# Own-token scores of a gated linear attention layer: from one column half of TensorE's array to both

## The chip, the cores and the metric

The kernel runs on the eight cores of one Trainium2 chip. Each core computes 64 of the 512 tokens from start to end; no core talks to another. The metric is the device time in microseconds of the slowest core.

## What is computed

One decoder layer with two groups of heads in parallel, gated linear attention (4 heads) and HGRN2 (8 heads), both in the form

```
S_t = diag(exp(log_g_t)) S_{t-1} + k_t v_t^T ;  o_t = S_t^T (scale * q_t)
```

Around it: `h = rmsnorm(x)`, one input projection for queries, keys, values, decays and gates, a per-head norm of `o`, a SiLU gate, one output projection, the residual and a last norm. All data are float32. Without the recurrence, the weight of key token j for query token i is `sum_d q[i,d] k[j,d] exp(b[i,d] - b[j,d])` for j <= i, where b is the running sum of the log decays.

## The kernel before

Each core gets a window of 512 tokens in which its own 64 (`OWN`) come first and all earlier tokens follow, turned around. Weights stream from memory in 144 pieces of 512 KB through a ring of slots (`raw`), issued by SyncE (SP, L380), which waits for TensorE to have used what the slot held. All the work on an engine is in one order, written out by hand as positions in this stream (`at(...)`): projections of keys and decays (L425, L444), of own columns (L468), then `mix` (L573), values (L596) and the output projection (L638).

The heads go in three groups of four, g = 0, 1, 2. For each group `scores(g)` (L522) on TensorE makes the weights. Those for past tokens (L540) go to `far`. Those among the 64 own tokens can't be had by one product, as the exponents would overflow. They are built from six levels, `LEVELS` = 32, 16, 8, 4, 2, 1: at level s the tokens stand in blocks of 2s, and the second half of each block is scored against the first, with the decay measured from the middle. So each level of each head is a product of `lk` (128 features x 64 key tokens, the weights of the array) with `ex` (128 features x 32 query tokens, the moving side): L545, 24 products for a group. Four more of 64 x 64 (L548) give the diagonal. All of them write to PSUM partitions 0 to 63, so they use the columns 0 to 63 of the array. `near` is two PSUM banks (`own_banks`).

VectorE then gathers them in `own_scores` (L1105), in three parts of two levels: a masked copy for each level from PSUM into `own_att` [64 tokens, 4 heads x 64] under `masks` (L1115), and one for the diagonal under `eye_m` (L1117), each waiting for the one before it. ScalarE (L826) and VectorE (L1125) turn `own_att` and `far` into the two parts of `mixer`, which TensorE's `mix` reads.

GpSimd makes the masks at the very start (L399 to L412), in a temporary `mtmp`. The banks are shared: `turn` (L472), a pair of transposes of own columns, writes to `vb[1]`, which `near` also uses. Hence the waits `pe.wait_ge(t_read, len(turned))` in a score and `pe.wait_ge(own_ok, len(scored))` in a turn.

Of the kernel before, what the change touches and what calls it, by code (L numbers as in the profile page):

```python
# [19 lines left out]
ALU = mybir.AluOpType  # L20
ACT = mybir.ActivationFunctionType
# [5 lines left out]
P = 128  # L27
# [152 lines left out]
def hymba_kernel(nc, xs, ws, lrx, wup2, par_d, xo, fn, out):  # L180
    with ExitStack() as ctx:
        place = {}

        def sb(name, shape, dt=F32):
            place[name] = -(-nc.sbuf_base // 32) * 32
            return ctx.enter_context(nc.sbuf_tensor(name, shape, dt))

        def over(name, at, shape, dt=F32):
            return nc.alloc_sbuf_tensor_at(name, shape, dt, offset=at)
# [24 lines left out]
        q_t = sb("q_t", [P, GC])  # L214
        q_dec = sb("q_dec", [P, GC])
        b_own = sb("b_own", [P, HEADS, OWN])
        own_att = sb("own_att", [OWN, GC])
        gate = sb("gate", [P, 16, OWN])
        gx, ge = sb("gx", [P, GC]), sb("ge", [P, GC])
        mtmp = over("mtmp", place["ge"], [OWN, GC])  # L220
        masks = sb("masks", [OWN, NLV, HALF], U8)
        eye_m = sb("eye_m", [OWN, GC], U8)
        ident = sb("ident", [P, P])
        pairs = sb("pairs", [P, P])
        ones = sb("ones", [P, P])
# [40 lines left out]
        turn_banks = [vb[1]] * 6 + [kb[0]]  # L266
        z_banks = [ab[1], vb[0], ab[0], ab[1]]
        past_banks = [ab, ab, kb]
        own_banks = [vb, vb, [cb, tb]]


        par_in, lr_in, up_in, res_in, fn_in, out_done = (
# [116 lines left out]
        @block.gpsimd  # L389
        def _(pool):  # L390
            step = Steps(pool, p_step)
            step(pool.memset(ident[:, :], 0.0))
            step(pool.affine_select(out=ident[:, :], in_=ident[:, :], compare_op=ALU.not_equal, fill=1.0, base=0,
                                    pattern=[[-1, P]], channel_multiplier=1))
            for s in range(2):
                c = slice(s * OWN, (s + 1) * OWN)
                step(pool.tensor_tensor(pairs[:, c], ident[:, 0:OWN], ident[:, OWN:P], ALU.add))
            pool.sem_inc(consts, 1)
            for l, s in enumerate(LEVELS):  # L399
                m, nb = mtmp[:, 0:HALF], OWN // (2 * s)  # L400
                step(pool.memset(m, 1.0))
                step(pool.affine_select(out=m, in_=m, compare_op=ALU.is_ge, fill=0.0, base=0,
                                        pattern=[[0, HEADS], [-2 * s, nb], [0, s]], channel_multiplier=1))
                step(pool.affine_select(out=m, in_=m, compare_op=ALU.is_ge, fill=0.0, base=s - 1,
                                        pattern=[[0, HEADS], [2 * s, nb], [0, s]], channel_multiplier=-1))
                step(pool.tensor_copy(masks[:, l, :], m))
            step(pool.memset(mtmp[:, :], 0.0))
            step(pool.affine_select(out=mtmp[:, :], in_=mtmp[:, :], compare_op=ALU.not_equal, fill=1.0, base=0,
                                    pattern=[[0, HEADS], [-1, OWN]], channel_multiplier=1))
            step(pool.tensor_copy(eye_m[:, :], mtmp[:, :]))  # L410
            step(pool.memset(own_att[:, :], 0.0))
            pool.sem_inc(masks_ok, 1)  # L412
            pool.wait_ge(rs_ps, 1)
            step(pool.memset(lk[:, :, :], 0.0))
            pool.sem_inc(lk_zero, 1)

        @block.tensor
        def _(pe):
# [53 lines left out]
            def turn(g):  # L472

                pe.wait_ge(c_read, g + 1)
                pe.wait_ge(consts, 1)
                if g == 0:
                    pe.wait_ge(rs_col_ok, 1)
                else:
                    pe.wait_ge(t_read, g)
                if g == 6:  # L480
                    pe.wait_ge(k_read, 11)
                elif scored:
                    pe.wait_ge(own_ok, len(scored))
                turned.append(g)
                t = turn_banks[g][:, 0:GC].rearrange("p (s j t) -> p s j t", s=2, j=2)
                for j in range(2):
                    mm = pe.transpose(t[:, :, j, :], c_slots[g][:, j * P:(j + 1) * P], ident[:, :])
                mm.then_inc(t_ps, 1)
# [33 lines left out]
            def scores(g):  # L522

                far, near = past_banks[g], own_banks[g]
                pe.wait_ge(key_ok, 4 * g + 4)
                pe.wait_ge(pair_ok, g + 1)
                pe.wait_ge(t_read, len(turned))
                scored.append(g)
                if g == 0:
                    pe.wait_ge(g_ok, GLA_H)  # L530
                elif g == 1:
                    pe.wait_ge(a_ok, 1)
                else:
                    pe.wait_ge(k_read, 12)
                    pe.wait_ge(c_read, 7)
                for j in range(JT):
                    for h in range(HEADS):
                        to = far[j // 2][:, (j % 2) * GC + h * OWN:(j % 2) * GC + (h + 1) * OWN]
                        first = OWN if j == 0 else 0
                        pe.matmul(to[first:P, :], keys[:, h, j * P + first:(j + 1) * P],  # L540
                                  q_dec[:, h * OWN:(h + 1) * OWN], start=True, stop=True)
                for l in range(NLV):
                    for h in range(HEADS):
                        c = (l % 4) * HALF + h * OWN // 2
                        pe.matmul(near[l // 4][0:OWN, c:c + OWN // 2], lk[:, l, h * OWN:(h + 1) * OWN],  # L545
                                  ex[:, l, 1, h * OWN // 2:(h + 1) * OWN // 2], start=True, stop=True)
                for h in range(HEADS):
                    mm = pe.matmul(near[1][0:OWN, GC + h * OWN:GC + (h + 1) * OWN], keys[:, h, 0:OWN],  # L548
                                   q_t[:, h * OWN:(h + 1) * OWN], start=True, stop=True)
                mm.then_inc(score_ps, 1)  # L550

            def mix(i):
# [99 lines left out]
                for _ in range(WARM):  # L652
                    pe.matmul(vb[1][:, 0:P], ones[:, :], ones[:, :], start=True, stop=True)

            turned, scored = [], []
            todo = {}

            def at(n, f, *a):
# [37 lines left out]
        def _(act):  # L696
# [122 lines left out]
            def mixer_hi(g, js):  # L819
                far = past_banks[g]  # L820
                act.wait_ge(score_ps, g + 1)
                act.wait_ge(rs_col_ok, 1)
                for j in js:
                    if j == 0:
                        act.wait_ge(own_ok, g + 1)
                        act.activation(mixer[0:OWN, g, 0, 0, :], own_att[:, :], ACT.Copy, scale=rs_col[0:OWN, 0:1])  # L826
                        mm = act.activation(mixer[OWN:P, g, 0, 0, :], far[0][OWN:P, 0:GC], ACT.Copy,
                                            scale=rs_col[OWN:P, 0:1])
                        continue
                    mm = act.activation(mixer[:, g, j, 0, :], far[j // 2][:, (j % 2) * GC:(j % 2 + 1) * GC], ACT.Copy,  # L830
                                        scale=rs_col[:, j:j + 1])
                mm.then_inc(a_hi, 1)
# [83 lines left out]
        def _(dve):  # L916
# [188 lines left out]
            def own_scores(g, part):  # L1105
                near = own_banks[g]
                dve.wait_ge(score_ps, g + 1)
                if g == 0:
                    dve.wait_ge(masks_ok, 1)
                else:  # L1110
                    dve.wait_ge(a_ok, g)
                for l, s in levels(part):
                    _, to = halves(own_att[:, :], s)
                    c = (l % 4) * HALF
                    step(dve.copy_predicated(to, blocks(masks[:, l, :], s), blocks(near[l // 4][0:OWN, c:c + HALF], s)))  # L1115
                if part == PARTS - 1:
                    step(dve.copy_predicated(own_att[:, :], eye_m[:, :], near[1][0:OWN, GC:2 * GC]))  # L1117
                    dve.sem_inc(own_ok, 1)

            def mixer_lo(g, part, js):  # L1120
                far = past_banks[g]
                dve.wait_ge(a_hi, 2 * g + part + 1)

                def low(rows, j, src):
                    return dve.scalar_tensor_tensor(out=mixer[rows, g, j, 1, :], in0=src, scalar=rs_col[rows, j:j + 1],  # L1125
                                                    in1=mixer[rows, g, j, 0, :], op0=ALU.mult, op1=ALU.subtract)

                for j in js:
                    if j == 0:
                        low(slice(0, OWN), 0, own_att[:, :])  # L1130
                        mm = low(slice(OWN, P), 0, far[0][OWN:P, 0:GC])
                        continue
                    mm = low(slice(0, P), j, far[j // 2][:, (j % 2) * GC:(j % 2 + 1) * GC])
                if part == 1:
                    mm.then_inc(a_ok, 1)
# [162 lines left out]
```

## Time and profile before

| | us |
|---|---|
| median of 2 runs (374.15 and 377.07) | 375.61 |
| the profiled execution | 374.64 |
| its span, slowest core (core 7; all cores 369.3 to 372.9) | 372.9 |
| TensorE busy in it | 359.1 |
| VectorE busy | 169.0 |
| ScalarE busy | 129.5 |
| GpSimd busy | 17.0 |

The granted TensorE clock was 0.989 of full speed on that core. TensorE's matmuls (PE) and its weight loads (PEld) are two rows of the profile that overlap. An fp32 product leaves two records of each kind. Ends of matmuls are modelled, starts are read.

### The profile page before, as it was taken

How to read it: one execution, taken by the hardware profiler on the slowest of the kernel's cores; microseconds unless marked ns; L12 is line 12 of the kernel's file. 1: busy time of each engine (PE TensorE's matmuls, PEld its weight loads, DVE VectorE, ACT ScalarE, POOL GpSimd, SP SyncE). 2: the span in 40 equal slices, each digit the busy share in tenths (PEclk: the TensorE clock that was granted, in tenths of full speed). 3: DMA queues.
4: the chain of work that ended last, by engine and by line, in shares of the span. 5: the costliest groups of instructions: out<-in, count | busy, mean ns of one | idle time of the engine just before them, and what ended most of it. 6: DMA issues, size and time to landing. Idle time of an engine off the chain costs nothing.

```text
span 372.9 us, 5603 instructions; the slowest of 8 cores (369.3 to 372.9 us)
## 1 busy us (share of the span) xinstructions
PE 359.1 (96%) x2292; PEld 260.3 (70%) x2292; DVE 169.0 (45%) x311; ACT 129.5 (35%) x198; POOL 17.0 (5%) x37
## 2 busy tenths in 40 slices
PE   6999999999999999999999999999899999999982
PEld 6788885667678876778877778879777766666320
DVE  2899625568480565650672534771512311111112
ACT  2977302656250766540654353430200000001201
POOL 7900001000000000000000000000000000000000
PEclk9899999999999999999999999999999999999997
DMA  5999910497777276885578899996699476675972
GB/s 141 328 314 356 312 61 0 108 279 219 246 256 246 114 225 227 248 260 171 166 257 256 232 262 343 337 341 235 149 333 348 186 225 227 225 226 177 324 233 57
DMA packets 24729, 86.24 MB, mean 231 GB/s; under 512 B 2944, under 2 KB 3072, under 8 KB 24704
## 3 DMA queue, kind: packets, MB, share of 16 engines
q1 hardware_dynamic: 24624, 85.76, 72.8%
q8 instruction: 18, 0.29, 0.3%
q10 hardware_dynamic: 80, 0.13, 0.2%
q14 instruction: 7, 0.06, 0.1%
HBM read 85.35 MB, written 0.52 MB: 230 GB/s over the span
## 4 chain that ended last, share of the span: by engine, by line
PE 86%; DMA 6%; DVE 4%; ACT 2%; issue 0%; SPq 0%; DVEq 0%; ACTq 0%
PE kb L425 24%; PE ab L573 17%; PE cb L468 8%; PE vb L596 7%; PE tb L468 6%; DMA raw<-ws 6%; PE kb L444 5%; PE kb L638 4%; PE tb L444 3%; PE cb L444 3%; PE ab L540 2%; PE vb L545 2%; PE ab L495 1%; PE kb L540 1%; PE ab L519 1%; DVE r_lo L943 1%
## 5 line engine op out<-in xcount | busy, mean ns | idle before, releaser
L425 PE MATMUL kb<-h,w_split 128*128 128x512 f32 x384 | 92.0, 395 | 0.0
L425 PEld LDWEIGHTS kb<-h,w_split 128*128 128x128 f32 x384 | 70.8, 188 | 19.2 <-issue 4.6
L573 PE MATMUL ab<-mixer,r_hi 128*128 128x256 f32 (+1 forms) x256 | 65.7, 347 | 1.8 <-DVE mixer L1125 1.0
L573 PEld LDWEIGHTS ab<-mixer,r_hi 128*128 128x128 f32 x256 | 42.7, 189 | 13.6 <-issue 4.0
L573 PE MATMUL ab<-mixer,r_lo 128*128 128x256 f32 (+1 forms) x128 | 43.0, 336 | 0.0
L1141 DVE TENSOR_SCALAR mixed_in<-ab,par 128x512 f32<-128x512 f32 x16 | 12.0, 751 | 56.0 <-PE ab L573 56.0
L596 PE MATMUL vb<-raw,mixed_in 128*64 128x128 f32 (+1 forms) x384 | 32.9, 314 | 0.0
L947 DVE TENSOR_TENSOR w_split<-raw,w_split 128x1024 fp32r<-128x1024 f32 x24 | 29.4, 1224 | 6.8 <-ACT w_split L733 5.0
L638 PE MATMUL kb<-raw,mixed 128*64 128x512 f32 x128 | 29.3, 596 | 1.3 <-DMA raw<-ws 1.3
L468 PE MATMUL cb<-raw,h_own 128*64 128x256 f32 x256 | 30.2, 383 | 0.0
L596 PEld LDWEIGHTS vb<-raw,mixed_in 128*64 128x64 f32 x384 | 22.1, 136 | 10.1 <-issue 5.7
L733 ACT ACTIVATE w_split<-raw 128x1024 fp32r<-128x1024 f32 (+1 forms) x24 | 24.8, 1034 | 9.5 <-PE tb L444 7.7
L444 PE MATMUL kb<-h,w_split 128*128 128x512 f32 x96 | 24.6, 402 | 3.0 <-ACT w_split L713 2.6
L573 PEld LDWEIGHTS ab<-mixer,r_lo 128*128 128x128 f32 x128 | 24.3, 190 | 2.8
L468 PEld LDWEIGHTS cb<-raw,h_own 128*64 128x64 f32 x256 | 18.1, 137 | 10.8 <-issue 3.6
L444 PEld LDWEIGHTS kb<-h,w_split 128*128 128x128 f32 x96 | 18.3, 193 | 7.4 <-ACT w_split L713 2.8
L468 PE MATMUL tb<-raw,h_own 128*64 128x256 f32 x192 | 23.0, 384 | 0.0
L838 ACT ACTIVATE o_out<-vb 128x512 f32<-128x512 f32 x2 | 1.2, 598 | 57.0 <-PE vb L596 57.0
L638 PEld LDWEIGHTS kb<-raw,mixed 128*64 128x64 f32 x128 | 8.6, 137 | 17.3 <-issue 13.1
L468 PEld LDWEIGHTS tb<-raw,h_own 128*64 128x64 f32 x192 | 13.0, 137 | 8.4 <-issue 2.8
L726 ACT ACTIVATE r_hi<-raw 128x1024 fp32r<-128x1024 f32 x8 | 8.4, 1056 | 19.4 <-DMA raw<-xs 19.4
L933 DVE SCALAR_TENSOR_TENSOR h<-x_raw,par,h 128x512 fp32r<-128x512 f32 x16 | 12.0, 785 | 6.3 <-ACT h L715 6.3
(157 smaller groups left out, 366.4 us busy)
## 6 DMA issues: line engine op xcount, KB each, us to landing
raw<-ws SPq DMA_DIRECT2D x143, 512.0 KB, 7.3
raw<-xs SPq DMA_DIRECT2D x8, 512.0 KB, 14.6
x_raw<-xs SPq DMA_DIRECT2D x7, 512.0 KB, 15.1
x_raw<-xs SPq DMA_DIRECT2D x2, 256.0 KB, 6.6
raw<-ws SPq DMA_DIRECT2D x2, 256.0 KB, 7.4
x_res<-xo SPq DMA_DIRECT2D x2, 256.0 KB, 5.3
fnb<-fn SPq DMA_DIRECT2D x2, 256.0 KB, 6.1
out<-y_fin SPq DMA_DIRECT2D x3, 128.0 KB, 2.6
```

Of the source, the lines that this page charges most:

```text
L425: mm = pe.matmul(bank[:, :], a[:, s, cs], b[:, k, :], start=(k == 0 and j == 0), stop=(k == KT - 1 and j == 2))
L444: mm = pe.matmul(k_banks[h][:, :], a[:, s, c:c + P], b[:, k, :], start=(k == 0 and j == 0), stop=(k == KT - 1 and j == 2))
L468: mm = pe.matmul(c_banks[g % 2][rows, 0:256], h_own[:, k, :], raw[:, r, c:c + 256], start=(k == 0), stop=(k == KT - 1))
L540: pe.matmul(to[first:P, :], keys[:, h, j * P + first:(j + 1) * P], q_dec[:, h * OWN:(h + 1) * OWN], start=True, stop=True)
L573: mm = pe.matmul(to, r[:, j, bs], moving, start=(j == 0 and step == 0), stop=(j == JT - 1 and step == 2))
L596: mm = pe.matmul(v_banks[MIX[i][0]][rows, to + low * width:to + (low + 1) * width], mixed_in[:, i % 2, e, h * OWN:(h + 1) * OWN], raw[:, r ...
L638: mm = pe.matmul(out_banks[half][rows, :], mixed[:, b, :], raw[:, r, s * 512:(s + 1) * 512], start=(b == 0), stop=(b == 15))
L726: act.activation(r_hi[:, :, c], raw[:, r, :].rearrange("p (j c) -> p j c", j=JT), ACT.Copy).then_inc(hi_ok, 1)
L733: act.activation(w_hi[:, w % SPL, c], raw[:, r, c], ACT.Copy).then_inc(hi_ok, 1)
L933: mm = dve.scalar_tensor_tensor(out=h_lo[:, k, :], in0=src, scalar=par[:, k:k + 1], in1=h_hi[:, k, :], op0=ALU.mult, op1=ALU.subtract)
L947: dve.tensor_tensor(w_lo[:, w % SPL, :], raw[:, r, :], w_hi[:, w % SPL, :], ALU.subtract).then_inc(lo_ok, 1)
L1141: dve.tensor_scalar(mixed_in[:, i % 2, :, :], ab[i % 2][:, :].rearrange("p (b c) -> p b c", b=2), par[:, m:m + 1], None, ALU.mult).then_in ...
```

## The change

- `scores`: the products of heads 0 and 1 write to partitions 0 to 63, those of heads 2 and 3 to partitions 64 to 127, in turns, and all levels and the diagonal lie in one bank (6 x 64 + 128 columns).
- `own_scores` copies [128, 64] for a level and [128, 128] for the diagonal, and then moves the lower half to the columns of heads 2 and 3 by one plain copy.
- `masks` and `eye_m` are made for 128 partitions, one side after the other.
- A turn no longer waits for `own_ok`; a score waits for `t_read` only in the third group.

```diff
-        own_att = sb("own_att", [OWN, GC])
+        own_att = sb("own_att", [P, GC])
-        masks = sb("masks", [OWN, NLV, HALF], U8)
-        eye_m = sb("eye_m", [OWN, GC], U8)
+        masks = sb("masks", [P, NLV, OWN], U8)
+        eye_m = sb("eye_m", [P, HALF], U8)
...
-        own_banks = [vb, vb, [cb, tb]]
+        own_banks = [vb[0], vb[0], tb]
...
-            for l, s in enumerate(LEVELS):
-                m, nb = mtmp[:, 0:HALF], OWN // (2 * s)
...
+            for side, rows in enumerate(SIDES):
+                for l, s in enumerate(LEVELS):
+                    m, nb = mtmp[:, 0:OWN], OWN // (2 * s)
+                    step(pool.memset(m, 1.0))
+                    step(pool.affine_select(out=m, in_=m, compare_op=ALU.is_ge, fill=0.0, base=-OWN * side,
+                                            pattern=[[0, 2], [-2 * s, nb], [0, s]], channel_multiplier=1))
+                    step(pool.affine_select(out=m, in_=m, compare_op=ALU.is_ge, fill=0.0, base=OWN * side + s - 1,
+                                            pattern=[[0, 2], [2 * s, nb], [0, s]], channel_multiplier=-1))
+                    step(pool.tensor_copy(masks[rows, l, :], m[rows, :]))
+                m = mtmp[:, 0:HALF]
+                step(pool.memset(m, 0.0))
...
+                step(pool.tensor_copy(eye_m[rows, :], m[rows, :]))
...
                 if g == 6:
                     pe.wait_ge(k_read, 11)
-                elif scored:
-                    pe.wait_ge(own_ok, len(scored))
-                turned.append(g)
...
-                pe.wait_ge(t_read, len(turned))
-                scored.append(g)
...
                     pe.wait_ge(k_read, 12)
-                    pe.wait_ge(c_read, 7)
+                    pe.wait_ge(t_read, 7)
...
                 for l in range(NLV):
-                    for h in range(HEADS):
-                        c = (l % 4) * HALF + h * OWN // 2
-                        pe.matmul(near[l // 4][0:OWN, c:c + OWN // 2], lk[:, l, h * OWN:(h + 1) * OWN],
-                                  ex[:, l, 1, h * OWN // 2:(h + 1) * OWN // 2], start=True, stop=True)
-                for h in range(HEADS):
-                    mm = pe.matmul(near[1][0:OWN, GC + h * OWN:GC + (h + 1) * OWN], keys[:, h, 0:OWN],
-                                   q_t[:, h * OWN:(h + 1) * OWN], start=True, stop=True)
+                    for low in range(2):
+                        for s, rows in enumerate(SIDES):
+                            h, c = 2 * s + low, l * OWN + low * OWN // 2
+                            pe.matmul(near[rows, c:c + OWN // 2], lk[:, l, h * OWN:(h + 1) * OWN],
+                                      ex[:, l, 1, h * OWN // 2:(h + 1) * OWN // 2], start=True, stop=True)
+                for low in range(2):
+                    for s, rows in enumerate(SIDES):
+                        h, c = 2 * s + low, (NLV + low) * OWN
+                        mm = pe.matmul(near[rows, c:c + OWN], keys[:, h, 0:OWN], q_t[:, h * OWN:(h + 1) * OWN],
+                                       start=True, stop=True)
...
                 for l, s in levels(part):
-                    _, to = halves(own_att[:, :], s)
-                    c = (l % 4) * HALF
-                    step(dve.copy_predicated(to, blocks(masks[:, l, :], s), blocks(near[l // 4][0:OWN, c:c + HALF], s)))
+                    _, to = halves(own_att[:, 0:HALF], s)
+                    step(dve.copy_predicated(to, blocks(masks[:, l, :], s), blocks(near[:, l * OWN:(l + 1) * OWN], s)))
                 if part == PARTS - 1:
-                    step(dve.copy_predicated(own_att[:, :], eye_m[:, :], near[1][0:OWN, GC:2 * GC]))
+                    step(dve.copy_predicated(own_att[:, 0:HALF], eye_m[:, :], near[:, NLV * OWN:]))
+                    step(dve.tensor_copy(own_att[0:OWN, HALF:GC], own_att[OWN:P, 0:HALF]))
                     dve.sem_inc(own_ok, 1)
```

Readers of `own_att` (L826, L1127) take its first 64 partitions.

## Rows read from the trace of the kernel before

**Rows 1.** The page: busy time, share of the span and instructions of each engine.

```profile
PE 359.1 (96%) x2292; PEld 260.3 (70%) x2292; DVE 169.0 (45%) x311; ACT 129.5 (35%) x198; POOL 17.0 (5%) x37
```

**Rows 2.** TensorE's waits: engine, line, releaser: us in total, times, longest.

```profile
PE kb L638 <- DMA raw<-ws: 1.3, 2, 1.1
PE ab L573 <- DVE mixer L1125: 1.0, 1, 1.0
PE kb L444 <- DVE w_split L947: 0.4, 1, 0.4
```

**Rows 3.** The chain that ended last: start us, us, engine, tile, line.

```profile
258.18 1.98 PE cb L545 x32
260.17 0.93 PE tb L545 x16
261.10 0.51 PE tb L548 x8
261.63 0.31 DVE own_att L1115
...
263.89 0.45 DVE own_att L1117
...
292.53 1.02 PE vb L596 x16
...
339.24 1.94 PE vb L596 x32
...
350.89 13.54 DMA raw<-ws
```

**Rows 4.** Timeline of weight loads: start us, us, engine, line, operation, shapes, count.

```profile
117.39 2.75 PEld L540 LDWEIGHTS ab<-q_dec,keys 128*128 128x128 f32 x24
...
258.11 1.94 PEld L545 LDWEIGHTS cb<-ex,lk 128*64 128x64 f32 x32
...
292.46 0.20 PEld L596 LDWEIGHTS vb<-raw,mixed_in 128*64 128x64 f32 x4 [0.35 <-issue]
```

**Rows 5.** Groups by form: line, engine, operation | busy us, mean ns | idle before.

```profile
L596 PEld LDWEIGHTS vb<-raw,mixed_in 128*64 128x64 f32 x384 | 22.1, 136 | 10.1 <-issue 5.7
L540 PEld LDWEIGHTS ab<-q_dec,keys 128*128 128x128 f32 x48 | 5.5, 192 | 0.1
L545 PEld LDWEIGHTS cb<-ex,lk 128*64 128x64 f32 x32 | 1.9, 138 | 0.1
L1115 DVE COPY_PREDICATED own_att<-masks,cb 64x128 f32<-64x128 uint8 x4 | 1.2, 294 | 6.9 <-PE tb L548 6.8
L1115 DVE COPY_PREDICATED own_att<-masks,tb 64x128 f32<-64x128 uint8 x2 | 0.9, 438 | 0.1
L1117 DVE COPY_PREDICATED own_att<-eye_m,tb 64x256 f32<-64x256 uint8 x1 | 0.4, 442 | 0.0
L983 DVE COPY sq_sum<-sq 128x1024 f32<-128x1024 f32 x1 | 0.8, 778 | 0.0
L974 DVE COPY rs_col<-vb 128x4 f32<-128x4 f32 x1 | 0.2, 165 | 0.1
```

**Rows 6.** Timelines of GpSimd and VectorE: start us, us, engine, line, operation.

```profile
2.48 0.20 POOL L401 MEMSET mtmp<- 64x128 f32 x1 [0.15 <-POOL pairs L397]
...
18.28 0.30 POOL L411 MEMSET own_att<- 64x256 f32 x1
...
13.01 1.76 DVE L933 SCALAR_TENSOR_TENSOR h<-x_raw,par,h 128x512 fp32r<-128x512 f32 x2 [0.51 <-ACT h L715]
25.68 1.41 DVE L933 SCALAR_TENSOR_TENSOR h<-x_raw,par,h 128x512 fp32r<-128x512 f32 x2
...
126.02 0.63 DVE L1115 COPY_PREDICATED own_att<-masks,vb 64x128 f32<-64x128 uint8 x2 [0.21 <-DVE logit L999]
```

**Rows 7.** Waits of SyncE's queue: line, releaser: us in total, times, longest.

```profile
SPq L380 <- PE vb L596: 62.4, 16, 8.0
```

More of the change, by code:

```diff
@@ L216, in hymba_kernel @@
         b_own = sb("b_own", [P, HEADS, OWN])
-        own_att = sb("own_att", [OWN, GC])
+        own_att = sb("own_att", [P, GC])
         gate = sb("gate", [P, 16, OWN])
         gx, ge = sb("gx", [P, GC]), sb("ge", [P, GC])
-        mtmp = over("mtmp", place["ge"], [OWN, GC])
-        masks = sb("masks", [OWN, NLV, HALF], U8)
-        eye_m = sb("eye_m", [OWN, GC], U8)
+        mtmp = over("mtmp", place["ge"], [P, GC])
+        masks = sb("masks", [P, NLV, OWN], U8)
+        eye_m = sb("eye_m", [P, HALF], U8)
         ident = sb("ident", [P, P])
@@ L398, in _ @@
             pool.sem_inc(consts, 1)
-            for l, s in enumerate(LEVELS):
-                m, nb = mtmp[:, 0:HALF], OWN // (2 * s)
[L401 to L410, printed above, removed]
+            for side, rows in enumerate(SIDES):
[9 more added lines that the diff above has]
+                step(pool.memset(m, 0.0))
+                step(pool.affine_select(out=m, in_=m, compare_op=ALU.not_equal, fill=1.0, base=-OWN * side,
+                                        pattern=[[0, 2], [-1, OWN]], channel_multiplier=1))
+                step(pool.tensor_copy(eye_m[rows, :], m[rows, :]))
             step(pool.memset(own_att[:, :], 0.0))
@@ L653, in warm_up @@
                     pe.matmul(vb[1][:, 0:P], ones[:, :], ones[:, :], start=True, stop=True)
-            turned, scored = [], []
             todo = {}
@@ L825, in mixer_hi @@
                         act.wait_ge(own_ok, g + 1)
-                        act.activation(mixer[0:OWN, g, 0, 0, :], own_att[:, :], ACT.Copy, scale=rs_col[0:OWN, 0:1])
+                        act.activation(mixer[0:OWN, g, 0, 0, :], own_att[0:OWN, :], ACT.Copy, scale=rs_col[0:OWN, 0:1])
                         mm = act.activation(mixer[OWN:P, g, 0, 0, :], far[0][OWN:P, 0:GC], ACT.Copy,
@@ L1129, in mixer_lo @@
                     if j == 0:
-                        low(slice(0, OWN), 0, own_att[:, :])
+                        low(slice(0, OWN), 0, own_att[0:OWN, :])
                         mm = low(slice(OWN, P), 0, far[0][OWN:P, 0:GC])
```

## The prediction

> **What bounds the kernel now.** I read the page first. TensorE is busy for 96% of the span, against 45% for VectorE [rows 1]. A share alone doesn't say that TensorE is the bound at every place, so the second view is the table of its own waits: it lists seven lines, the largest that lie inside the work being 1.3 us for weights at the end and 1.0 us for the mixer after the third set of scores [rows 2]. TensorE sets the pace nearly everywhere. The third view, the chain that ended last, gives the places the change touches: each set of scores has a block of products among a core's own tokens, 48 records at line 545 and 8 at line 548. The third block, in its two banks, takes 1.98 + 0.93 + 0.51 = 3.42 us; there are three in all, and this one stands for the pattern [rows 3]. An fp32 product leaves two records, so 56 records are 28 products.
>
> The question is what one such record costs and why. The weight loads tell it: the 32 of line 545 stretch over 1.94 us and one lasts 138 ns, so 31 steps take 1.80 us, 58 ns each [rows 4, 5]. At line 540, where the weights have 128 columns and the moving side 64, 24 loads stretch over 2.75 us with 192 ns for one: 23 steps in 2.56 us, 111 ns each [rows 4, 5]. Twice the weight columns cost 53 ns more, so a step is about 53 ns of loading 64 columns and 5 ns besides. The block is bound by loading weights into one column half while the other half idles.
>
> **The change part by part.** *Products on two halves.* The 28 products stay, but each is followed by one on the other half. Line 596 already works like that. There, four loads of 64 columns fall into 0.20 us, each lasting about 136 ns [rows 4, 5]: the fourth began some 0.06 us after the first. At the one-sided step it would have begun 3 x 58 = 174 ns after it. So loads of the two halves run at the same time, and a pair of records should cost one step of 58 ns. The block becomes 28 x 58 = 1.62 us instead of 56 x 58 = 3.25 us; the 0.17 us around it stays. Gain 1.63 us per set, 4.9 us for three. The bounds: the gain can't be larger, since each half still loads its own 28 tiles. From below, no two-sided stretch of the trace is faster than 32 records in 1.94 us, 61 ns for a record [rows 3]; at that the block would take 3.4 us and the gain is nothing. But those records move 128 columns, and by the 53 ns of 64 loaded columns 128 moving ones cost about 107 ns per pair, which leaves the loads hidden; the row nearest to the new block is the one with the four loads, so I take 1.63.
>
> *Own scores on VectorE.* The six masked copies go from 64 x 128 to 128 x 64, the diagonal one from 64 x 256 to 128 x 128, and one plain copy is added. A masked copy takes 294 ns at 128 columns and 442 ns at 256, so 1.16 ns a column and 146 ns fixed; the two finest levels take 438 ns [rows 5]. Four at 64 columns are 4 x 220, two fine ones 2 x 292, the diagonal 294. The plain copy lies between 165 ns for 4 columns and 778 ns for 1024 [rows 5]: 239 ns for 128. Together 2.0 us. The seven copies now run from 261.63 to 264.34, 2.71 us [rows 3], of which 2.49 are the copies themselves, so 0.03 us passes at each; with eight of these the new chain takes 2.2. For the third set this lies on the path: TensorE sits idle 1.0 us there until the mixer is ready [rows 2], so 0.5 us of that goes. Bounds: if a masked copy cost its instruction and not its columns, the added copy alone would lose 0.24 us; at most 0.5 is won. I take 0.5, as both rows show a cost by columns. In the first two sets TensorE has other work and doesn't wait for own_att, so 0.
>
> *Waits and banks.* The products go to one bank, and a turn no longer waits for own_ok nor a score for all turns. TensorE's waits [rows 2] hold no line for either, so 0; the work that hides them is the projections queued between a score and the next turn. No instruction of SP moves: its wait for the third scores comes earlier with them.
>
> *Masks on GpSimd.* 27 instructions become 54, each on half the columns. The old ones began at 2.5 us and end with the fill of own_att at 18.6 [rows 6]; at half to full price the new ones end between 18.6 and 35. The first reader is the masked copy at 126.02 [rows 6], which covers all of it. What it can touch is VectorE beside it: a pair at line 933 takes 1.76 us while masks are made and 1.41 after [rows 6], and TensorE waited 0.4 us once for VectorE there [rows 2]. Fewer columns at that moment could give back 0.35 us, a longer stretch could cost 0.35 on a later pair or two. I take 0 and keep plus or minus 0.35.
>
> *Sum.* 4.9 + 0.5 = 5.4 us. The profiled execution took 374.64 us, 1.7 us more than its span, so it would take 369.2. It lies 1.0 us under the median of the runs shown, 375.61, and on that median the forecast is 370.2 us, 1.4% less.
>
> **Does it reach the end?** All of the blocks lie ahead of a tail in which the last weights take 13.54 us from issue to landing [rows 3]. That tail moves along if its transfers wait for TensorE to free a slot, and the queue's waits say so: 62.4 us for line 596 alone [rows 7].
>
> **The rivals.**
> *Fed too slowly.* The 58 ns could be the pace at which products reach the array rather than the weight load. Then two halves give nothing, the block stays at 56 x 58, and only VectorE's 0.5 us is won: 375.1 us. For it speaks that no long stretch runs faster; against it the step of 111 ns at 128 columns and the four loads in 0.20 us [rows 4]. Chance 0.10. The Trainium skill has a rule that way in "TensorE: Matmul & The Clock Gate", section "Wait — 56ns, not 53.3ns?": if matmuls are decoded in software, one takes about 62 ns and this becomes the bound for short ones. By that rule the block would take an estimated 56 x 62 = 3.5 us and nothing would be won; the step of 58 ns lies just below it, which neither confirms nor buries it. Something between, half of the 4.9 us won, gives 372.7; chance 0.07.
>
> *Given back at the end.* If the weights of the tail were bound by transfer and not by release, the 5.4 us would turn into waiting there, up to 375.6. For it speaks the 1.3 us that TensorE already waits [rows 2]; against it the queue's waits [rows 7]. Chance 0.06, at 374.
>
> *Slower.* Where the array changes from 128 columns to 64 its weight loads pause for 0.35 us [rows 4]. If a change of halves cost such a pause for each pair, a block would take 28 x 0.35 = 9.8 us, 6.5 more than now, and the kernel 375.6 + 19.6 - 0.5 = 394.7 us. It is decided at 116 ns per pair, where gain turns to loss. Against it: 16 records on alternating halves take 1.02 us, 128 ns per pair with 128 moving columns [rows 3], which the columns explain. Chance 0.03. "TensorEngine Tiling (Array Packing)" in the Trainium skill, section "Key Properties", says that changing the tiling mode drains the engine while changing only the tile does not; by that rule this rival is out.
>
> **How the numbers follow.** Forecast 0.74 at 370.2 us; its own range is 367.8 to 372.2: from 375.6 less 5.4, less the 0.35 and the other half us of idle time, and then the spread of the runs shown (374.15 to 377.07, 1.5 us each way). With the half-way case and some of the tail case the range is 367.8 to 373.6, which leaves out most of the case of no gain and the slower one, and about 2 in 10. Two per cent, about what a measurement of this kernel can tell from no change, is 7.5 us; the whole forecast is less. Faster by more needs all bounds and luck with the runs: 0.06. Within 2%: 0.91. Slower by more is the slower rival: 0.03.
>
> **What would show it.** Right: the block at 1.7 to 1.8 us in each set; weight loads of line 545's successor in twos, a few ns apart; own scores of the third set in 2.2 us; TensorE's wait before its mix near 0.5 us; the tail's transfers issued about 5 us earlier. Wrong: a block still at 3.4 us (fed), at 2.0 or more (part), or longer (pauses); a longer wait for weights at the end; a new wait of TensorE for VectorE before 30 us.

## The result and the profile after

The changed kernel takes 370.17 us (median of 11 runs, 368.37 to 371.19) against 375.38 of the kernel before (median of nine). Some executions of any of these kernels fall into a slower state, several per cent longer at a lower granted clock; medians and ratios leave them out here and below. The ratio is 0.9855, with a 95% interval of 0.9825 to 0.9884: 5.4 us less, by the interval 4.4 to 6.6 (5.2 between the medians), and within the 2% that count as no change. The profiled execution took 370.56 us, with a span of 368.9.

The page of the kernel after, on its slowest core (core 0, where [rows 1] and [rows 2] are of core 7): busy time of each engine, and TensorE's waits (engine, line, releaser: us in total, times, longest):

```profile
PE 353.8 (96%) x2292; PEld 254.4 (69%) x2292; DVE 167.0 (45%) x314; ACT 129.4 (35%) x198; POOL 28.0 (8%) x64
```

```profile
PE kb L446 <- ACT w_split L712: 4.5, 1, 4.5
...
PE kb L638 <- DMA raw<-ws: 1.2, 2, 1.0
PE ab L573 <- DVE r_lo L942: 0.6, 1, 0.6
PE ab L573 <- DVE mixer L1124: 0.6, 1, 0.6
```

TensorE has as many instructions as before and is busy 5.3 us less. Its wait for the mixer fell from 1.0 to 0.6 us, the wait for the last weights stayed (1.3 before, 1.2 after). The 4.5 us at L446 are the first weights, which land late on this core in this execution; on the cores of the kernel before the same wait is between 0.4 and 4.8 us where it occurs, so it belongs to the execution and not to the change.

The chain of the kernel after, third set of scores and the end (start us, us, what), against [rows 3]:

```profile
256.13 1.52 PE tb L543 x48
257.65 0.28 PE tb L548 x8
...
257.96 0.24 DVE own_att L1113
...
259.36 0.32 DVE own_att L1113
...
259.70 0.31 DVE own_att L1115
...
260.03 0.23 DVE own_att L1116
...
260.43 0.51 ACT mixer L825
...
346.86 13.33 DMA raw<-ws
```

Levels and diagonal take 1.52 + 0.28 = 1.80 us, where it was 3.42. The eight copies into own_att run from 257.96 to 260.26, 2.30 us, where seven took 2.71.

The timelines of weight loads and of GpSimd after, against [rows 4] and [rows 6] (start us, us, engine, line, operation):

```profile
256.06 1.48 PEld L543 LDWEIGHTS tb<-ex,lk 128*64 128x64 f32 x48
...
5.76 0.23 POOL L407 CAST masks<-mtmp 64x64 uint8<-64x64 f32 x1
...
13.20 1.09 POOL L407 CAST masks<-mtmp 64x64 uint8<-64x64 f32 x1
...
29.73 1.30 POOL L412 CAST eye_m<-mtmp 64x128 uint8<-64x128 f32 x1
31.10 0.31 POOL L413 MEMSET own_att<- 128x256 f32 x1
...
18.27 1.41 DVE L932 SCALAR_TENSOR_TENSOR h<-x_raw,par,h 128x512 fp32r<-128x512 f32 x2
```

Groups by form after, against [rows 5] (line, engine, operation | busy us, mean ns of one | idle before):

```profile
L543 PEld LDWEIGHTS tb<-ex,lk 128*64 128x64 f32 x48 | 1.5, 138 | 0.1
L1113 DVE COPY_PREDICATED own_att<-masks,tb 128x64 f32<-128x64 uint8 x6 | 1.5, 256 | 5.3 <-PE tb L548 5.1
L1116 DVE COPY own_att<-own_att 64x128 f32<-64x128 f32 x3 | 0.7, 222 | 0.1
L1115 DVE COPY_PREDICATED own_att<-eye_m,tb 128x128 f32<-128x128 uint8 x1 | 0.3, 301 | 0.0
```

48 loads lie within 1.48 us and one lasts 138 ns, so 24 pairs are (1.48 - 0.14) / 23 = 58 ns apart. The two loads of a pair start 7 ns apart in the records. A load of one half takes as long as before; the loads of the other half now run beside it.

Where did the time come from? A core that waited little in both traces shows it. Timelines of core 1, first the kernel before, then after: the first key product, and the first product that follows the last output product.

```profile
59.23 2.09 PE L425 MATMUL kb<-h,w_split 128*128 128x512 f32 x8
...
362.51 0.38 PE L646 MATMUL tb<-yss,pairs 128*128 128x1 f32 x2
```

```profile
58.39 2.77 PE L427 MATMUL kb<-h,w_split 128*128 128x512 f32 x11
...
356.43 0.38 PE L646 MATMUL tb<-yss,pairs 128*128 128x1 f32 x2
```

That is 303.28 us before and 298.04 after, 5.24 less. Three sets give 3 x 1.63 = 4.9, the mixer 0.4. This stretch, cut at the start of the last output product instead, is what the experiments below call *the stretch*: 302.8 us before on six cores and 297.5 after on four, the others waiting longer somewhere. It leaves out the start, where weights land earlier or later from one execution to the next.

### The profile page after: what moved, and what is told of

Its sections match the earlier page's. It is cut to its first block, busy times and chain, and to the rows that moved or that the text cites. A ratio compares the mean times of both kernels' runs of the same rounds, so it can differ in the third digit from the quotient of the medians.

```text
span 368.9 us, 5627 instructions; the slowest of 8 cores (363.9 to 368.9 us)
## 1 busy us (share of the span) xinstructions
PE 353.8 (96%) x2292; PEld 254.4 (69%) x2292; DVE 167.0 (45%) x314; ACT 129.4 (35%) x198; POOL 28.0 (8%) x64
## 4 chain that ended last, share of the span: by engine, by line
PE 88%; DMA 6%; DVE 3%; ACT 2%; issue 0%; SPq 0%; DVEq 0%; ACTq 0%
PE kb L427 25%; PE ab L573 18%; PE cb L470 8%; PE vb L596 7%; PE kb L446 6%; DMA raw<-ws 6%; PE tb L470 6%; PE kb L638 4%; PE tb L446 3%; PE cb L446 3%; PE ab L537 2%; PE ab L494 1%; PE kb L537 1%; PE vb L543 1%; PE ab L518 1%; DVE r_lo L942 1%
## 5 line engine op out<-in xcount | busy, mean ns | idle before, releaser
L427 PE MATMUL kb<-h,w_split 128*128 128x512 f32 x384 | 92.0, 395 | 0.0
L427 PEld LDWEIGHTS kb<-h,w_split 128*128 128x128 f32 x384 | 70.8, 188 | 19.2 <-issue 4.6
L446 PE MATMUL kb<-h,w_split 128*128 128x512 f32 x96 | 24.7, 404 | 4.5 <-ACT w_split L712 4.5
L446 PEld LDWEIGHTS kb<-h,w_split 128*128 128x128 f32 x96 | 18.4, 195 | 9.3 <-ACT w_split L712 4.6
```

What stands on the lines that cost most here:

```text
L427: mm = pe.matmul(bank[:, :], a[:, s, cs], b[:, k, :], start=(k == 0 and j == 0), stop=(k == KT - 1 and j == 2))
L446: mm = pe.matmul(k_banks[h][:, :], a[:, s, c:c + P], b[:, k, :], start=(k == 0 and j == 0), stop=(k == KT - 1 and j == 2))
```

## The experiments

The theory: a record of the block costs 58 ns because the weights of 64 columns are loaded, and two column halves load at the same time. The first rival: 58 ns is the pace at which products reach the array. The second: part of the gain is lost in waits or at the end. Edits are against the kernel after unless said otherwise; medians are of 4 to 10 runs, ratios against the kernel before in the same session. From session to session the kernel before moved between 375.4 and 376.5 us, so differences of a microsecond between medians of different sessions say little, and the stretch says more.

**One half after the other.** The same products, sorted by side.

```diff
-                for l in range(NLV):
-                    for low in range(2):
-                        for s, rows in enumerate(SIDES):
+                for s, rows in enumerate(SIDES):
+                    for l in range(NLV):
+                        for low in range(2):
...
-                for low in range(2):
-                    for s, rows in enumerate(SIDES):
+                for s, rows in enumerate(SIDES):
+                    for low in range(2):
```

> The changed kernel with the own products in another order: all 28 records of heads 0 and 1 (one column half), then all 28 of heads 2 and 3 (the other half). Same layout, one bank, same waits. Theory (the two halves load their weights at the same time, and only products next to each other in order can do so): the block is back at 56 x 58 ns, 3.4 us in each set instead of 1.8, and the kernel at 370.2 + 4.9 = 375.1 us. Rival (the gain comes from the one bank and the waits that went, the order doesn't matter): block 1.8 us, 370.2 us.

Measured: 374.28 us, ratio 0.995 (0.9932 to 0.9967), so 4.1 us are gone with the order alone by the medians; the stretch (301.1 on four cores) says 3.5 of its 5.3, three times the 1.17 us that a block grew by. The chain of this kernel, first set, and a timeline of its weight loads:

```profile
119.82 2.53 PE vb L543 x45
```

```profile
119.75 2.49 PEld L543 LDWEIGHTS vb<-ex,lk 128*64 128x64 f32 x45
122.13 0.13 PEld L548 LDWEIGHTS vb<-q_t,keys 128*64 128x64 f32 x1
122.16 0.14 PEld L543 LDWEIGHTS vb<-ex,lk 128*64 128x64 f32 x1
122.19 0.14 PEld L548 LDWEIGHTS vb<-q_t,keys 128*64 128x64 f32 x1
```

Levels and diagonal take 2.97 us (119.82 to 122.79), not 3.4. Where the order changes side, loads of the two halves still interleave, 30 ns apart as from 122.13 on; everywhere else they are 58 ns apart. Loads of different halves run together only when they stand close together in the program. So the order is the cause, and the expected block was too long by 0.45 us because about eight records still overlap at two of the changes of side.

**Four quarters.** Each tile of 64 keys is cut into two of 32, four products side by side; the diagonal (not shown) likewise.

```diff
                 for l in range(NLV):
                     for low in range(2):
-                        for s, rows in enumerate(SIDES):
+                        for kh in range(2):
+                            for s in range(2):
...
+                                rows, key = slice(64 * s + 32 * kh, 64 * s + 32 * kh + 32), h * OWN + 32 * kh
```

> The changed kernel with each own product cut into two of 32 weight columns, on four column quarters of the array in turn: 112 records in a block instead of 56, the same result. Theory (a step is the load of one tile's columns, 27 ns for 32, and 5 ns besides, four tiles at a time): 28 steps of 32 ns, 0.9 us, the block 1.1 us instead of 1.8, the kernel 368.1 us. Rival (products reach the array no faster than the 29 ns per record of the changed kernel): 112 x 29 = 3.2 us, the block 3.4 us, the kernel 375 us.

Measured: 369.27 us, ratio 0.9807 (0.9768 to 0.9846). The chain of its first set:

```profile
121.43 0.93 PE vb L545 x64
122.36 0.26 PE vb L552 x16
```

Twice as many records (96 for the levels; the chain lists those on it) take 0.93 us where 48 took 1.52. From the first to the last start it is 0.83 us, 95 intervals of 8.8 ns per record, 35 ns for a step of four. That settles the first rival, which needed at least 58 per record. The diagonal stays at 0.26 us: with the same 32 weight columns but 64 moving ones, four of its records take about 60 ns, so there the moving side sets the step, which the expectation had forgotten. The stretch is 295.9 us where nothing else waits, 1.6 less. The medians differ by 0.9 only, within what sessions differ by. TensorE meets two new waits, the first on the slowest core, the second on core 6:

```profile
PE ab L577 <- DVEq L1050: 1.2, 1, 1.2
```

```profile
PE kb L427 <- issue: 0.7, 1, 0.7
```

In the first, the last group of own columns stands in VectorE's queue behind the split of the first rows into `r_hi` and `r_lo`. The second, 0.6 us on core 0 too, comes back below as a stall.

**The levels twice.** All level products are computed two times, into the same places.

```diff
-                for l in range(NLV):
+                for l in list(range(NLV)) + list(range(NLV)):
```

> The changed kernel with the level products of each own block done twice over, to the same places: 24 pairs of records more in each set, 24 x 58 ns = 1.4 us, three times. Theory (TensorE's time in the block reaches the end whole): 370.2 + 4.2 = 374.4 us, the last weights' wait as before. Rival (part of it disappears in the tail, where the last weights take 13 us to land): clearly less, down to 370.2 us.

Measured: 374.90 us, ratio 0.997 (0.9945 to 0.9994); the levels of the first set in the chain:

```profile
121.37 2.92 PE vb L543 x96
```

Three times 1.40 us were added and the kernel takes 4.7 us more; the stretch grew by 4.2, all of it. Nothing of these blocks is hidden by the tail.

**The dropped waits back.** A turn waits for own_ok again, and a score for all turns.

```diff
+                elif scored:
+                    pe.wait_ge(own_ok, len(scored))
+                turned.append(g)
...
+                pe.wait_ge(t_read, len(turned))
+                scored.append(g)
```

> The changed kernel with the two kinds of waits put back that the change took out: a turn waits for own_ok of all scores before it, a score for t_read of all turns before it. Theory (the projections queued between them hide both): own blocks of 1.8 us, no wait of TensorE on own_att or on the turned columns, 370 us within the spread of single runs. Rival (part of the gain was these waits): TensorE idle ahead of the turns after the first two scores, 0.5 us or more each.

Measured: one run of 370.85 us, blocks unchanged, no line for own_att or the turned columns among TensorE's waits on any core, and the wait for the mixer at 0.6 us. The dropped waits were worth nothing that this shows.

**The masks later.** GpSimd clears `lk` first, which waits for the row sums, and makes the masks behind that.

```diff
             pool.sem_inc(consts, 1)
+            pool.wait_ge(rs_ps, 1)
+            step(pool.memset(lk[:, :, :], 0.0))
+            pool.sem_inc(lk_zero, 1)
             for side, rows in enumerate(SIDES):
```

> The changed kernel with the masks made behind the lk fill, after about 60 us, and not in the first 31 us beside VectorE's splits. Theory (the longer stretch of masks costs nothing): 370.2 us, TensorE's waits for w_split in the first 20 us as in the changed kernel, 0 to 1.0 us by core. Rival (the masks slow VectorE where TensorE waits for it): these waits fall by 0.3 to 0.7 us and the kernel to about 369.7 us.

Measured: 371.01 us, ratio 0.986 (0.9828 to 0.9892). The masks end at 88.6 us instead of 31.4, TensorE's wait for VectorE at the first weights is 0.8 us where it occurs (0.8 to 1.0 after, 0.4 to 1.7 before), and the stretch is 297.5. The longer work on GpSimd costs nothing that the time shows where it stands.

**The mixer's first column last.** In each set ScalarE makes the mixer's part from far scores ahead of the part from own_att.

```diff
+                        act.activation(mixer[OWN:P, g, 0, 0, :], far[0][OWN:P, 0:GC], ACT.Copy,
+                                       scale=rs_col[OWN:P, 0:1])
                         act.wait_ge(own_ok, g + 1)
-                        act.activation(mixer[0:OWN, g, 0, 0, :], own_att[0:OWN, :], ACT.Copy, scale=rs_col[0:OWN, 0:1])
-                        mm = act.activation(mixer[OWN:P, g, 0, 0, :], far[0][OWN:P, 0:GC], ACT.Copy,
-                                            scale=rs_col[OWN:P, 0:1])
+                        mm = act.activation(mixer[0:OWN, g, 0, 0, :], own_att[0:OWN, :], ACT.Copy,
+                                            scale=rs_col[0:OWN, 0:1])
...
-                at(p["own"] + (PARTS + 1) * p["gap"], mixer_hi, g, (0, 1))
+                at(p["own"] + (PARTS + 1) * p["gap"], mixer_hi, g, (1, 0))
```

> The changed kernel with ScalarE's part of the mixer in another order: the scores of past tokens first, own_att last, in each set. In the third set own_att is ready at 260.3 us and ScalarE then works 1.5 us on three pieces of which two don't need it. Theory (own_att is what TensorE waits for before its mix): the three pieces end about 0.95 us earlier and TensorE's wait of 0.6 us there goes, 369.6 us. Rival (VectorE's three pieces or something else end the wait): 0.6 us stay.

Measured: 370.55 us, ratio 0.9843 (0.9812 to 0.9873). The wait for the mixer is gone on all cores, and the stretch falls to 296.8 where nothing else waits, 0.65 less. On four cores a wait for the last own columns stands ahead of the first mix, 0.7 to 2.7 us, most on core 3:

```profile
PE ab L573 <- DVEq L1047: 2.7, 1, 2.7
```

It is the wait that the quarters met, here with no product shortened against the kernel after, so an earlier TensorE is not its only cause. The 0.6 us that was left of the mixer's wait can be won, but the median, set by the slowest core, did not show it.

**The far scores on two halves.** The same treatment for the products ahead of the block: keys in two tiles of 64 in place of one of 128.

```diff
-                        first = OWN if j == 0 else 0
-                        pe.matmul(to[first:P, :], keys[:, h, j * P + first:(j + 1) * P],
-                                  q_dec[:, h * OWN:(h + 1) * OWN], start=True, stop=True)
+                        for side, rows in enumerate(SIDES):
+                            if j or side:
+                                pe.matmul(to[rows, :], keys[:, h, j * P + side * OWN:j * P + (side + 1) * OWN],
+                                          q_dec[:, h * OWN:(h + 1) * OWN], start=True, stop=True)
```

> The changed kernel with the mechanism put to the products ahead of the block: each product of 128 past keys (weights 128 columns, moving side 64) cut into two of 64 columns on the two halves. 24 records of 111 ns in a set become 24 pairs. Theory (the 111 ns are the load of 128 columns, two loads of 64 run at the same time): 24 x 58 = 1.4 us instead of 2.7, 1.27 less in each set, 3.8 in all, the kernel 366.4 us. Rival (halves of one head with the same moving side don't overlap): 48 x 58 = 2.8 us, 370.6 us.

Measured: 366.25 us, ratio 0.9738 (0.9719 to 0.9758). The chain of its first set:

```profile
117.24 1.69 PE ab L538 x53
...
119.10 1.20 PE vb L544 x42
...
120.74 0.43 PE kb L427
```

The whole set, from the first far score to the next key product, takes 3.50 us (117.24 to 120.74), where the kernel after has 3.29 + 1.52 + 0.26 = 5.07. Three times 1.57 are the 4.7 us by which the stretch shrank. Loading by halves pays for weights that once filled the array, too.

**All together.** Quarters, far halves and the mixer's order.

> Three of the experiments in one kernel: own products on four quarters, past products on two halves, ScalarE's mixer order. Theory (all three shorten the one chain of TensorE): 1.8 + 4.7 + 0.6 = 7.1 us less than the changed kernel, 363.1 us. Rival (something else becomes the bound; with less of TensorE's time ahead of the first mix, two cores already waited 0.6 and 1.1 us there for the own columns of the last queries): up to 1.1 us of it is given back on the slowest core, 364.2 us.

Measured: 370.69 us, ratio 0.9849 (0.9823 to 0.9875), no better than the kernel after. TensorE's waits on core 6, and the chain there:

```profile
PE vb L553 <- issue: 4.2, 1, 4.2
...
PE tb L546 <- issue: 2.1, 1, 2.1
```

```profile
118.91 0.96 PE vb L546 x66
119.87 4.21 issue
124.08 0.65 PE vb L553 x16
124.73 7.64 PE kb L427 x24
```

TensorE stands still for 4.21 us and waits for no engine and no data. The 24 records of key products behind it take 7.64 us, where the same 24 take 5.66 in the chain of the kernel after. The granted clock of this core is 0.73 on average from 124 to 133 us: it fell from 2.4 to 1.2 GHz for a part of them, as on five other cores; from 117 to 124, before that, TensorE was busy 2.87 us. Every core stalls at the same two places: behind TensorE's 1467th and 3771st record, weight loads, products and its waits on semaphores counted. They are 2304 = 9 x 256 apart, and the queue that brings instructions moves packets of 16 KB:

```profile
q8 instruction: 2, 0.03, 1.3%
```

These are two packets and 0.03 MB within 117 to 131 us (queue: packets, MB, share). The 256 records ahead of the first place take 1.98 us here, while the two packets around it start 3.5 to 5.0 us apart on the eight cores. That suggested that a packet brings 256 instructions, and that they are used up faster than they come. Two more readings bear it out. The pages of the kernel after and of this one count the packets of the whole span:

```profile
q8 instruction: 18, 0.29, 0.4%
```

```profile
q8 instruction: 20, 0.33, 0.4%
```

TensorE has 4656 records in the first and 5136 in the second, 259 and 257 for a packet. And the end of a stall follows the landing of a packet: on core 6 one starts at 121.02 us and takes 1.79, and TensorE goes on at 124.08, 1.3 us after it landed. At both places on all eight cores this is 1.2 to 1.6 us, while the stalls themselves last between 0.8 and 4.2.

**The same, with the count shifted.** 31 warming products at the start instead of 15: 16 products of four records each, so every later record is 64 further on.

```diff
-WARM = 15
+WARM = 31
```

> The kernel of e8 with 16 more warm-up products at the start, so that every later instruction of TensorE stands 64 places further on; the start may take up to 3 us longer. In e8 the two stalls stand at the 1467th and the 3771st record of TensorE on every core looked at, 2304 or 9 x 256 apart. Theory (the stalls stand where a 16 KB piece of the instruction stream ends, 256 instructions): they stay at the same counts, and so come 64 records earlier in the program, among the past products or the levels. Rival (something in the block itself stalls, between levels and diagonal in the first set): they stay at the same place of the program, at counts 64 higher.

Measured: 363.43 us (one run). The stall of the first set is gone; the one of the third set stands at the same 3771st record on three cores, with gaps of 0.66 to 0.81 us, and at none 64 further. The place belongs to the count and not to the block. The kernel with the quarters alone says so too: its 0.6 and 0.7 us at L427 stand behind the same 1467th record, which there lies among key products, and 256 records ahead of it take 3.95 us. The 16 products don't shorten the start: the first key product of the stretch comes at 59.7 us without and 59.9 with them, the mean of eight cores. What the records before each place take:

```
                          256 records ahead of the place take     gap, start to start, at the place
all together, 1st / 3rd   1.98 / 2.06 us                          1.9 to 4.4 / 1.0 to 2.3 us, all cores
count shifted, 1st / 3rd  3.59 / 4.00 us                          0 / 0 to 0.81 us
no quarters,  1st / 3rd   10.0 / 18.9 us                          0 / 0
```

256 records in 2 us stall TensorE, in 3.6 to 4.0 us hardly, in 10 not; and the small stalls of 0.2 to 0.7 us, in this kernel, the quarters alone and the last one below, also end 1.0 to 1.5 us after a packet landed. "Advanced Engine Details and Errata" in the Trainium skill, section "ISA Cache", says that an engine's instructions lie in cache lines of 16 KB, 256 instructions each. The multiple of 256 between the stalls and the packets of 16 KB agree with it. What makes a packet come late was not measured: the 16 DMA engines were 0.96 busy between 117 and 124 us on core 6, and no run took the data transfers away from that place.

**Without quarters.** Far halves and the mixer's order; after that also the last own columns ahead of VectorE's split of the first rows.

> The kernel of e8 without its quarters: past products on two halves and ScalarE's mixer order. In e8 TensorE stood still for 1.7 to 4.2 us in the first and 0.8 to 2.1 us in the third set, with no waiter named. Theory (its instructions came too late: 168 records in about 3 us are more than the stream brings; 144 are not): no such stall, 366.25 less 0.6, so 365.7 us. Rival (the order of ScalarE's work makes the stalls): stalls of 1 us or more here too, 368 us or more.

Measured: 366.35 us, ratio 0.9751 (0.9719 to 0.9782), no stall. The stretch is 292.2 us on the cores without other waits, 0.6 less than with the far halves alone (292.8), but the median, 366.25 there, shows nothing of it; the wait for the last weights is 0.9 to 1.3 us on the slowest cores.

One edit more moves VectorE's last own columns:

```diff
-                at(turn_at(g) + 9, own_columns, g)
+                at(LATE - 0.5 if g == 5 else turn_at(g) + 9, own_columns, g)
```

> e9 with one more edit: VectorE takes the own columns of the last queries (L1044) before it splits the first H piece and not after it. On some cores of the faster kernels TensorE waited 0.6 to 2.7 us ahead of its first mix for these columns, as VectorE was held up by the H piece, which landed late. Theory (the order of VectorE adds its 0.56 us to the late piece): the wait on such cores shrinks by 0.4 to 0.6 us, the kernel by up to 0.5 us, 365.2. Rival (the late transfer alone sets it): no difference, 365.7.

Measured: 365.63 us, ratio 0.9729 (0.9701 to 0.9757); the interval overlaps with the one before, so the 0.7 us are not clear. TensorE's wait for the last own columns is gone on all eight cores, here and in the next kernel. As it comes and goes from one execution to the next (none after, up to 2.7 us with the mixer's order), that is a sign and not a proof.

**Everything, with the count shifted.** All edits above that won something.

> Quarters for the levels, halves for far scores, the mixer's first column last, own columns of the last group ahead of the first H split, and 31 warming products in place of 40, so that the stretch of short weight loads lies elsewhere against the borders of 256 instructions. Theory that the missing gain of all edits together was stalls of TensorE's instruction stream: 365.6 of the version without quarters less 3 times 0.6 us for the quarters, and 0.8 given back by one stall in the third set: about 364.5 us, between 363 and 365; stalls under 1 us. Rival that the stalls fall wherever 336 instructions follow each other within 3 us, whatever the count: 1.7 to 4.2 us in the first set again and 368 or more.

(The text says 40 warming products; the kernel after has 15.) Measured: 362.60 us (five runs), ratio 0.9648 (0.9607 to 0.9689). On its slowest core, waits and the chain through the third set:

```profile
PE kb L643 <- DMA raw<-ws: 1.3, 2, 1.1
...
PE tb L546 <- issue: 0.5, 1, 0.5
```

```profile
250.12 0.66 PE tb L546 x48
250.78 0.45 issue
251.24 0.48 PE tb L546 x32
```

No stall in the first set, one of 0.2 to 0.5 us in the third on five cores, again behind record 3771. It takes 3.5% less than the kernel before and about 2% less than the changed one (370.17 to 362.60, in different sessions). That it is faster than the version with the count shifted is not shown: the one run of that, 363.43, lies among these (362.01 to 364.03).

## Why the prediction was right

- *The step of 58 ns is loading, and halves load together.* Right. 24 pairs are 58 ns apart, the block takes 1.80 us (1.79 forecast), and the order alone decides it. What the runs vary is the number of weight columns: a step is 111 ns at 128, 58 at 64 and 35 at 32. That it is the loading, and nothing else that grows with the columns, is the reading that fits these rows, not a separate measurement. The rival of a feeding pace fell with the quarters, at 8.8 ns per record. The rule from "TensorE: Matmul & The Clock Gate" in the Trainium skill, section "Wait — 56ns, not 53.3ns?", of about 62 ns per matmul when decoding is in software, does not describe this execution: the records of the quarters come seven times as fast. The half-way case, part of the gain only, is out too.
- *No pause at a change of halves.* Right: in each block 27 steps lead from pair to pair, and none is longer than 59 ns on any core. The rule in "TensorEngine Tiling (Array Packing)" in the Trainium skill, section "Key Properties", that only a change of mode drains the engine, agrees with these 58 ns.
- *Own scores in 2.2 us, TensorE's wait at 0.5.* Somewhat too low: 2.30 and 0.6. The term that was mis-sized is the masked copy: 0.24 us at 64 columns where 0.22 was read off the line through two widths, 0.31 instead of 0.292 for the two finest, 0.31 instead of 0.294 for the diagonal; the plain copy took 0.23 (0.24 forecast). The wait lost 0.4 us, not 0.5.
- *Masks between 18.6 and 35 us.* They end at 31.4 us on the slowest core and at up to 34.1 on the others, near the full price. The 0.35 us for VectorE beside them, which the sum put at nothing, did come: its pairs at line 933 took 1.76 and, at 17.08 us, 1.70 beside the old masks and take 1.41 beside the new ones on the core shown, as with the masks moved away. TensorE's wait for VectorE at the first weights fell from at most 1.7 us to 1.0, and it is small or missing on the cores that get these weights last, so no run shows it in the kernel's time.
- *Dropped waits and banks at nothing.* Put back, the waits cost nothing that one run shows. The banks were not tested by themselves; with the order undone and the one bank kept, most of the gain was gone.
- *The end moves along.* Right: an added 4.2 us came out whole, and the wait for the last weights stayed.
- *Sum.* 4.9 + 0.4 = 5.3 measured by parts, 5.24 on core 1, 5.2 between the medians; 5.4 was forecast. That the median, 370.17 us, falls on the 370.2 of the forecast is luck in part: the runs after spread over 2.8 us, and the prediction started from the median of two runs, 375.61, where nine give 375.38.

## What to carry to other kernels

The price of the short fp32 products here, with no more moving columns than weight columns, went with the columns of their weights: read the step between loads at two widths, and where fewer columns than the array has are loaded, put products of different column groups next to each other in the order of the program, as loads overlapped only there. It also paid to cut full-width weights in two (111 ns to 58). But count the instructions that this brings per microsecond: where 256 of them passed in 2 us, TensorE ran dry, and the saving of a whole edit turned into a stall.

## What was not expected of the hardware

- TensorE's stalls of 0.8 to 4.2 us behind fixed counts of records, 9 x 256 apart, when 256 records passed in about 2 us; each ended 1.2 to 1.6 us after an instruction packet landed. The granted clock fell to 1.2 GHz behind the first of them on six cores.
- With four quarters a step is 35 ns for four records; at 64 columns 58 ns, at 128 columns 111 ns [rows 4, 5].
- GpSimd's cast of 64 x 64 takes 0.23 us at 5.76, where VectorE is idle, and up to 1.20 us later (1.09 at 13.20), though one at 28.00 takes 0.24. A busy VectorE is not enough for it: with the masks made from 62 to 89 us, where VectorE was busy 17.2 of 27 us, all but one of 14 casts took at most 0.30. VectorE keeps 1.41 us a pair here, but with the old masks it gave way as well, up to 1.76. Which operations get in each other's way is not shown.
